# Transposing the attention weights of both heads with one DMA in the short slots

## The edit

In slots of up to 512 keys (blocks of queries 12 to 15 of a pair) both heads' weights go into one buffer, blocks of 128 keys alternating between the heads, and one DMA transposes them once both subtractions are done. The other slots keep one transpose for each head. Sizes and places in both rings are worked out again with the merged items.

```diff
+MERGE_KEYS = 512
-WB_OFF, WB_DEP = ring([slot_len(i // 2) for i in range(2 * NSL)], WBCAP)
-WT_SIZE = [slot_len(2 * (i // 2)) * 2 for i in range(2 * NSUP)]
+MERGED = [slot_len(n) <= MERGE_KEYS for n in range(NSL)]
+WB_ITEM = [(n, hh) for n in range(NSL) for hh in ((0,) if MERGED[n] else (0, 1))]
+WB_OFF, WB_DEP = ring([slot_len(n) * (2 if MERGED[n] else 1) for n, hh in WB_ITEM], WBCAP)
+WB_AT = {it: i for i, it in enumerate(WB_ITEM)}
+WT_ITEM = [(u, hh) for u in range(NSUP) for hh in ((0,) if MERGED[2 * u] else (0, 1))]
+WT_SIZE = [slot_len(2 * u) * (4 if MERGED[2 * u] else 2) for u, hh in WT_ITEM]
 WT_OFF, WT_DEP = ring(WT_SIZE, WTCAP)
+WT_AT = {it: i for i, it in enumerate(WT_ITEM)}
...
+        def wt_view(u, hh):
+            if MERGED[2 * u]:
+                return wT[WT_AT[u, 0]].rearrange("p (k h) q -> p k h q", h=2)[:, :, hh, :]
+            return wT[WT_AT[u, hh]]
...
         def wt_wait(e, g, hh):
-            e.wait_ge(s_wT[g % NWT][hh], 16 * (g // NWT + 1))
+            if hh == 0:
+                e.wait_ge(s_wT[g % NWT][0], 16 * (g // NWT + 1))
+            elif not MERGED[g % NSL]:
+                e.wait_ge(s_wT[g % NWT][1], 16 * sum(1 for m in range(g % NWT, g + 1, NWT) if not MERGED[m % NSL]))
...
-                    for hh in range(2):
-                        e.wait_ge(s_sub, 2 * g + hh + 1)
-                        j = 2 * (n // 2) + hh
-                        if g >= NWT:
-                            wt_wait(e, g - NWT, hh)
+                    if g >= NWT:
+                        wt_wait(e, g - NWT, 0)
+                        wt_wait(e, g - NWT, 1)
+                    for hh in ((0,) if MERGED[n] else (0, 1)):
+                        m = 2 if MERGED[n] else 1
+                        e.wait_ge(s_sub, 2 * g + hh + m)
+                        j = WT_AT[n // 2, hh]
                         if WT_DEP[j] is not None:
-                            e.wait_ge(s_pv, s * NSUP + WT_DEP[j] // 2 + 1)
-                        e.dma_start(out=wT[j][:, i:i + nblk, i * 128:(i + 1) * 128],
-                                    in_=wb[2 * n + hh], transpose=True).then_inc(s_wT[g % NWT][hh], 16)
+                            e.wait_ge(s_pv, s * NSUP + WT_ITEM[WT_DEP[j]][0] + 1)
+                        e.dma_start(out=wT[j][:, m * i:m * (i + nblk), i * 128:(i + 1) * 128],
+                                    in_=wb[WB_AT[n, hh]], transpose=True).then_inc(s_wT[g % NWT][hh], 16)
...
-                        d = WB_DEP[2 * n + hh]
-                        if d is not None:
-                            wt_wait(e, s * NSL + d // 2, d % 2)
-                        e.tensor_tensor(out=wb[2 * n + hh], in0=PiX[n][:, hh, 0:L],
-                                        in1=PiX[n][:, hh, 1:L + 1], op=ALU.subtract).then_inc(s_sub, 1)
+                        if MERGED[n]:
+                            it = WB_AT[n, 0]
+                            dst = wb[it].rearrange("p (b h k) -> p b h k", h=2, k=128)[:, :, hh, :]
+                            src = [PiX[n][:, hh, o:o + L].rearrange("p (b k) -> p b k", k=128) for o in (0, 1)]
+                        else:
+                            it = WB_AT[n, hh]
+                            dst = wb[it]
+                            src = [PiX[n][:, hh, o:o + L] for o in (0, 1)]
+                        if WB_DEP[it] is not None:
+                            dn, dh = WB_ITEM[WB_DEP[it]]
+                            wt_wait(e, s * NSL + dn, dh)
+                        e.tensor_tensor(out=dst, in0=src[0], in1=src[1], op=ALU.subtract).then_inc(s_sub, 1)
...
-                                               rhs=wT[2 * u + hh][:, j, 0:nq],
+                                               rhs=wt_view(u, hh)[:, j, 0:nq],
```

More of the change, by code:

```diff
@@ L291, in build_program @@
         PiX = [uview(24576 + 4 * PIX_OFF[n], 2 * (slot_len(n) + 2), F32).rearrange("p (h k) -> p h k", h=2) for n in range(NSL)]
-        wb = [uview(65536 + 2 * WB_OFF[i], slot_len(i // 2), BF16) for i in range(2 * NSL)]
+        wb = [uview(65536 + 2 * WB_OFF[i], slot_len(n) * (2 if MERGED[n] else 1), BF16) for i, (n, hh) in enumerate(WB_ITEM)]
         bgw = [uview(77824 + i * 8192, NCH * 512, BF16).rearrange("p (k n) -> p k n", k=NCH) for i in range(2)]
```

## The program it belongs to

```python
for start in range(0, seq, Q_BLOCK):                      # blocks of 128 queries
    end = start + Q_BLOCK
    logits = einsum('bqhd,bkhd->bhqk', qf[:, start:end], kf[:, :end])
    mask = s_idx < t_idx
    log_not_beta = where(mask, log_sigmoid(-logits), 0.0)
    later = cumsum(log_not_beta, axis=3, reverse=True) - log_not_beta
    weights = where(mask, exp(log_sigmoid(logits) + later), 0.0)
    outs.append(einsum('bhqk,bkhd->bqhd', weights, vf[:, :end]))
```

## The kernel as it stood

| before | |
| --- | --- |
| time, median of 3 runs | 2659.47 us (2651.19 to 2804.55) |
| profiled execution, span of its slowest core | 2653.7 us |
| busy PE, VectorE, GpSimd, ScalarE | 77%, 74%, 70%, 45% |
| chain that ended last | PE 47%, DMA 12%, issue 10%, VectorE 9%, SyncE's queue 8% |
| of it, transposes `R<-U` in flight, and their issue L467 | 9% and 4% |
| 512 transposes L467, issue to landing, median | 4.1 us |
| GpSimd subtraction L575, 512 of them | 1015.4 us busy |

### Profiler output for the unedited kernel

How to read it: one execution, slowest core, us unless ns; L and a number is a source line. 1 busy time by engine, 2 the same in 40 slices (tenths; PEclk the granted TensorE clock), 3 DMA queues, 4 the chain that set the end, 5 groups by cost and what they waited for, 6 DMA issues and landing times.

```text
span 2653.7 us, 40645 instructions; the slowest of 8 cores (2625.2 to 2653.7 us)
## 1 busy us (share of the span) xinstructions
PE 2036.1 (77%) x11720; PEld 949.9 (36%) x11720; DVE 1959.7 (74%) x1344; ACT 1203.3 (45%) x1707; POOL 1858.2 (70%) x1385
## 2 busy tenths in 40 slices
PE   4977777767776997669939777777687769955896
PEld 4433333333333443224414333333333334422342
DVE  3668988888985544847874888988798945556588
ACT  1755555645653323412236655555556613333122
POOL 1558887879875557637854788888799837674477
PEclk9998988988988998789969888888889989979998
DMA  5558997889885533564574679887989844445663
GB/s 115 110 80 144 153 150 119 141 147 148 131 154 107 96 72 64 118 192 146 172 187 79 108 126 171 145 139 120 145 147 153 167 82 88 93 75 108 193 190 120
DMA packets 764732, 344.69 MB, mean 130 GB/s; under 512 B 683076, under 2 KB 724036, under 8 KB 764518
## 3 DMA queue, kind: packets, MB, share of 16 engines
q1 hardware_dynamic: 621286, 258.18, 46.2%
q0 software_dynamic: 124800, 50.34, 17.0%
q10 hardware_dynamic: 18432, 33.56, 4.2%
HBM read 182.59 MB, written 58.72 MB: 91 GB/s over the span
## 4 chain that ended last, share of the span: by engine, by line
PE 47%; DMA 12%; issue 10%; DVE 9%; SPq 8%; ACT 6%; POOL 5%; POOLq 2%; DVEq 0%; ACTq 0%
PE po L645 13%; PE lg L645 11%; DMA R<-U 9%; DVE U L1056 7%; PE po L688 4%; PE lg L810 4%; SPq L467 4%; SPq L487 4%; PE po L754 4%; PE po L827 3%; POOL U L575 3%; ACT U L903 3%; PE lg L718 3%; PE po L784 2%; PE lg L784 2%
## 5 line engine op out<-in xcount | busy, mean ns | idle before, releaser
L1056 DVE TENSOR_TENSOR_SCAN U<-U,po 128x1536 f32<-128x1536 f32 (+15 forms) x512 | 1189.7, 2398 | 195.4 <-ACT U L903 195.3
L575 POOL TENSOR_TENSOR U<-U 128x1536 bf16<-128x1536 f32 (+15 forms) x512 | 1015.4, 1998 | 181.7 <-DVE U L1056 138.8
L903 ACT ACTIVATE U<-lg 128x1024 f32<-128x1024 f32 (+3 forms) x640 | 545.1, 900 | 41.9 <-PE lg L724 21.3
L645 PE MATMUL po<-hT,wsA 128*128 128x512 bf16 x1824 | 470.4, 411 | 20.8 <-ACT sg L966 15.7
L754 PE MATMUL po<-R 128*64 128x256 bf16 (+1 forms) x2304 | 181.5, 314 | 218.6 <-DMA R<-U 199.1
L645 PE MATMUL lg<-hT,wsA 128*128 128x512 bf16 x1248 | 294.1, 394 | 59.3 <-ACT sg L966 51.0
L718 PE MATMUL lg<-U 64*128 64x512 bf16 (+3 forms) x1280 | 224.4, 374 | 145.1 <-ACT U L903 141.7
L645 PEld LDWEIGHTS po<-hT,wsA 128*128 128x128 bf16 x1824 | 177.0, 104 | 258.0 <-issue 98.2
L645 PE MATMUL po<-hT,U 128*128 128x512 bf16 x1024 | 259.7, 403 | 0.0
L754 PEld LDWEIGHTS po<-R 128*64 128x64 bf16 x2304 | 150.1, 128 | 246.2 <-issue 244.6
L645 PEld LDWEIGHTS lg<-hT,wsA 128*128 128x128 bf16 x1248 | 124.8, 101 | 225.2 <-issue 92.7
(11 more groups left out here) (108 smaller groups left out, 2602.8 us busy)
## 6 DMA issues: line engine op xcount, KB each, us to landing
U<-x SPq DMA_DIRECT2D x64, 512.0 KB, 7.1
U<-gates SPq DMA_DIRECT2D x64, 512.0 KB, 4.2
wsA<-w_in POOLq DMA_DIRECT2D x96, 256.0 KB, 6.5
gates<-sg ACTq DMA_DIRECT2D x64, 256.0 KB, 3.5
gates<-R ACTq DMA_DIRECT2D x64, 256.0 KB, 3.6
y<-U SPq DMA_DIRECT2D x32, 512.0 KB, 5.5
U<-w_in POOLq DMA_DIRECT2D x8, 1024.0 KB, 10.8
R<-U SPq DMA_TRANSPOSE x512, 4.1
```

The lines of the kernel that those rows point to most:

```text
L575: e.tensor_tensor(out=wb[2 * n + hh], in0=PiX[n][:, hh, 0:L], in1=PiX[n][:, hh, 1:L + 1], op=ALU.subtract).then_inc(s_sub, 1)
L645: ins = e.matmul(out=acc, lhsT=wt[:, kc, :], rhs=rhs3[:, kc, t4 * 512:(t4 + 1) * 512], start=(kc == 0), stop=(kc == NCH - 1))
L903: e.activation(out=PiX[n][:, :, 1 + p_ * 512: 1 + p_ * 512 + m], in_=lg[nqk % 2][:, :].rearrange("p (h k) -> p h k", h=2)[:, :, 0:m], func ...
L1056: e.tensor_tensor_scan(out=PiX[n][:, hh, 1:L + 1], data0=PiX[n][:, hh, 1:L + 1], data1=zb, initial=1.0, op0=ALU.mult, op1=ALU.max).then_in ...
```

## Expected

The prediction took attention to be bound by a loop through 512 transposes in SyncE's queue, with TensorE idle 199.1 us; savings on the path summed to about 0, a few us at most, giving 2654 us, range 2630 to 2680.

## Measured

The edit saved 0.53% of the run time.

| | before | after |
| --- | --- | --- |
| time, median of 6 runs each | 2658.07 us | 2639.18 us |
| ratio, interval of 95% | | 0.9947 [0.9929, 0.9964] |
| profiled execution, span of its slowest core | 2653.7 us | 2636.7 us |
| chain that ended last: SyncE's issues of transposes | 4% | 3% |
| TensorE idle until a transpose had landed | 199.1 us | 182.3 us |

A forecast was written before the change was run, and what follows sets the result against it.

The forecast's parts named there:

- the zero of the sum: On the path: neither saved issues nor later weights reach TensorE, so about 0, a few us gained at most.
- 64 issues fewer give SyncE's queue about 75 us back: Last four slots of each pair: 64 of 512 issues saved at 1.17 us each, about 75 us of SyncE's queue.
- The products of the short slots have over 12 us of slack at each end of a pair: Pair ends: short slots' transposes land over 12 us before the products of 8 and 4 matmuls, so TensorE gains nothing.
- The long slots keep their places and, but for one wait that ends a product earlier, their waits: Long slots: places and first product's wait stay; only the next one's first head is freed earlier, 594 instead of 599.55 us.
- the way to slower: Merged transfers landing late hold the two short products: 16 pair ends, about 4 us each, 64 us, 2720 us; chance 0.06.

The follow-up runs named there:

- the last experiment: The changed kernel plus one single-block 128 x 128 transpose issued ahead of each merged one in the last pair's four short slots; 0.9978 of the time of before.

## Afterwards

### Why the prediction was right on the time and wrong about the gain

The prediction was 2654 us, no gain on the path but a few microseconds, in a range of 2630 to 2680; measured were 2639.18 us, inside the range, and a ratio of 0.9947 [0.9929, 0.9964], a gain of about 14 us. It is below 2%, as forecast, but it is a gain and not the zero of the sum; that the time fell in the range is owed to the range's width of 50 us.

- **64 issues fewer give SyncE's queue about 75 us back: right.** Its idle time until GpSimd had written weights rose from 305.6 to 371.3 us, by 66 us.
- **The products of the short slots have over 12 us of slack at each end of a pair: this step failed.** It was read at one pair end and applied to all 16. There it stands, although the rows it was read from end too early: the last of the eight short transposes went at 582.51 us and had landed by 584.75, 14.8 us ahead of its product. There is slack at all 14 pair ends that another pair follows, 4.0 to 16.2 us and about 11 us at the median of all cores, since the next pair's projections and long slots lie between the short slots and the products that read them, and the queue catches up meanwhile. At the last pair of each sequence nothing follows, and on every core the products of 8 and of 4 matmuls started within 0.2 us of the landing of the transposes they read, so without slack. There, at the end of the first sequence on the slowest core, the kernel before waited 3.35, 3.80 and 4.33 us ahead of its last three products, in a row of issues 1.30 to 1.37 us apart that were themselves the chain. With half the issues the last stretch of a sequence, from the product of 12 matmuls on, fell from 11.06 to 6.52 us and from 11.07 to 7.32 us (mean of the cores): 8.3 us.
- **The main cause of the gain is that SyncE issues half as many transposes in the last four slots of each sequence, where its issues set the pace: 8.3 of about 14 us.** With only the last pair of each sequence merged the kernel took 0.9939 [0.9914, 0.9963] of the time of before, a gain of the whole's size within the intervals from 8 of the 64 slots. With the change kept and one small transpose more issued in each of these slots, about 8 us went back, 0.9978 [0.9966, 0.9990], and the stretches were 11.51 and 12.21 us.
- **The long slots keep their places and, but for one wait that ends a product earlier, their waits: right.** The placement in the two kernels gives these slots the same places in the ring of transposed weights. From a sequence's first product to the last pair's product of 12 matmuls it took 635.21 us before and 633.26 after, and 632.24 and 632.70 in the second sequence.
- **The merged transfer could land late and hold the short products (the way to slower): it did not.** At the end of one pair the merged transposes landed in 2.4 to 3.1 us where one head's took 2.4 to 4.0, and were issued in about 1199 ns instead of 1174.
- **Not foreseen, and gaining nothing there:** TensorE has fewer waits at the pair ends and takes 0.4 us less from the product of 12 matmuls to that of 4 at each of the other 14, but from there to the next pair's first product it takes 0.65 us more (13.48 instead of 12.83 us, the mean of both sequences).

What stays open: the last stretches account for about 8 of the 14 us. A part of the rest comes with the other seven pairs: with only these merged the mean span of the eight cores was 2636.9 us instead of 2642.5, 5.6 us less, though the ratio of the slowest cores, 0.9977 [0.9949, 1.0005], is not clear of no change. Which step this shortens is not shown. In the profiled executions before and after the change the mean span fell by 12.6 us: 8.3 us in the last stretches, 1.5 us in the attention ahead of them, and 4.2 us between the first sequence's last product with V and the second's first one, where the change alters no engine's work; the start and the end took 1.3 us longer. The parts don't add up exactly either: with the last pair alone the mean span fell by 14.7 us, at a granted clock of 0.903 instead of 0.899, and with the seven others by 5.6 us, which makes 20 us. Issuing the second head's transposes from another queue, without merging, was not tried. The Trainium skill (DMA: Bandwidth & Descriptors, section "Silent corruption: two transposing streams in flight at once") says that transposes of two issuing engines that are in flight together can corrupt each other's output; no run here shows it.

### What to carry to other kernels

Slack that is read at one place of a loop needn't hold at another: here the iterations with a successor had 4 to 16 us of it and the last one none. So look at the last iteration by itself, since what the next one hides is bare there. Ask there what spaces the last steps: a chain of issues of one queue, evenly spaced and with the producer long done, was here a limit by the number of transfers, and joining transfers lifted it. Most of what a change in all iterations gains can then come from the last.

### What the runs showed of the hardware

In the short slots the issue of a transpose hardly depends on its size. In the last pair before the change the transposes of one head took 1163 ns at the median; after it, one head's and merged ones together took 1204 ns, the last two merged ones on the chain 1.21 and 1.19 us; a single block of 128 x 128 took 1120 ns. With the waits between them SyncE issued one transpose of a head every 1.30 to 1.37 us among the last seven of the sequence before the change. The issues were measured in these lines (before, after, and the additional blocks of the last experiment):

```profile
L467 SPq DMA_TRANSPOSE R<-U x11: 1091/1163/1266, 820.9 to 834.5; - x11
```

```profile
L484 SPq DMA_TRANSPOSE R<-U x8: 1167/1204/1856, 821.3 to 832.3; - x8
```

```profile
L486 SPq DMA_TRANSPOSE U<-U x4: 1119/1120/1137, 825.9 to 834.1; - x4
```

The Trainium skill (DMA: Bandwidth & Descriptors, section "Rules for kernel authors") advises to coalesce many small transfers into one, as those under 64 KB pay mostly overhead. The rows agree for the issue: the block of 32 KB takes nearly as much of the queue's time as a merged transpose several times its size.
